# VectorE adds the causal mask within the decay differences, and GpSimd's masking instruction goes

## What was changed

In a `decay` step VectorE issued two subtractions, one for each head, each over the two chunks of the block. Now it issues four scalar_tensor_tensor, one for each head and chunk, each over 128 columns: row minus the column's scalar, plus the mask `tri`. GpSimd no longer takes part in `decay`, and ScalarE's exponential waits for VectorE's last instruction.

```diff
--- before.py
+++ after.py
@@ -428,7 +428,7 @@
         z_stored = [sem("b_zst0"), sem("b_zst1")]
         g_act = sem("b_gact"); g_dve = sem("b_gdve"); g_pe = sem("b_gpe"); g_out = sem("b_gout")
         rows_in = sem("b_rows")
-        diff_done = sem("b_diff"); mask_done = sem("b_mask"); decay_done = sem("b_decay"); dbeta_done = sem("b_dbeta")
+        mask_done = sem("b_mask"); decay_done = sem("b_decay"); dbeta_done = sem("b_dbeta")
         edge_dve = sem("b_edged"); edge_act = sem("b_edgea"); gl_done = sem("b_gl"); qexp = sem("b_qexp"); qd_done = sem("b_qd")
         gram_ready = sem("b_gram"); gram_used = sem("b_gramu")
         v_ready = sem("b_vr"); vb_done = sem("b_vb"); k_ready = sem("b_kr"); kd_done = sem("b_kd")
@@ -588,12 +588,7 @@
                 for i in range(N_IT):
                     g = i - 1
                     for s in plans[i]:
-                        if s[0] == "decay":
-                            b = s[2]
-                            pool.wait_ge(diff_done, 4 * i + b + 1)
-                            x = gams(i, b).rearrange("p a b c -> p (a b) c")
-                            nc.gpsimd.tensor_tensor(x, x, bc(tri[:], 1, 4), ALU.add).then_inc(mask_done, 1)
-                        elif s[0] == "dexp":
+                        if s[0] == "dexp":
 
                             b = s[2]
                             pool.wait_ge(decay_done, 4 * i + b + 1)
@@ -989,11 +984,12 @@
                             elif NT * g + 2 * b:
                                 dve.wait_ge(write_ready, NT * g + 2 * b)
                             for a in range(2):
-                                last = nc.vector.tensor_tensor(
-                                    gams(i, b)[:, :, a, :],
-                                    rows[:, 1, a, 2 * b * P:(2 * b + 2) * P].rearrange("p (c t) -> p c t", c=2),
-                                    bc(cols[:, 2 * b:2 * b + 2, 32 + 2 * i + a], 2, P), ALU.subtract)
-                            last.then_inc(diff_done, 1)
+                                for c in range(2):
+                                    t = 2 * b + c
+                                    last = nc.vector.scalar_tensor_tensor(
+                                        gam[:, slot(i, t), a, :], rows[:, 1, a, t * P:(t + 1) * P],
+                                        cols[:, t, 32 + 2 * i + a:33 + 2 * i + a], tri[:], ALU.subtract, ALU.add)
+                            last.then_inc(mask_done, 1)
                         elif s[0] == "edge":
                             p = s[1]
                             dve.wait_ge(rows_in, 64 * (p + 1))
```

## The program it belongs to

```python
gc = jnp.cumsum(to_chunks(g)[..., 0], axis=-1)
lower = idx[:, None] >= idx[None, :]
decay = jnp.exp(jnp.where(lower, gc[..., :, None] - gc[..., None, :], -jnp.inf))
a_mat = jnp.where(strict, jnp.einsum('bhncd,bhnsd->bhncs', kb, k) * decay, 0.0)
...
qk = jnp.where(lower, jnp.einsum('bhncd,bhnsd->bhncs', q, k) * decay, 0.0)
...
def step(state, inp):
    qd, qkc, uc, wc, kd, gl = inp
    v_new = uc - jnp.einsum('bhcd,bhde->bhce', wc, state)
    o = jnp.einsum('bhcd,bhde->bhce', qd, state) + jnp.einsum('bhcs,bhse->bhce', qkc, v_new)
    state = state * gl[..., None, None] + jnp.einsum('bhcd,bhce->bhde', kd, v_new)
    return state, o
```

## The kernel as it stood

| what | value |
|---|---|
| time, median of 3 | 2214.41 us (2213.15 to 2221.6) |
| profiled execution: its own time, its span | 2219.61 us, 2217.8 us |
| TensorE matmul busy | 2064.5 us (93%) |
| VectorE busy | 1240.3 us (56%) |
| ScalarE busy | 847.0 us (38%) |
| GpSimd busy | 136.7 us (6%) |
| TensorE, VectorE, GpSimd busy in the 100 us from 440 to 540 | 95.49, 78.21, 13.92 us |
| subtractions L992, VectorE, 128x256, 64 of them | 411 to 940 ns, median 420 |
| mask addition L595, GpSimd, 128x512, 32 of them | 41.7 us, mean 1303 ns |
| beta product L605, GpSimd, 128x256, 64 of them | 45.9 us, mean 738 ns |

### Its profile

How to read it: one execution, slowest core, us unless ns; L and a number is a source line. 1 busy time by engine, 2 the same in 40 slices (tenths; PEclk the granted TensorE clock), 3 DMA queues, 4 the chain that set the end, 5 groups by cost and what they waited for, 6 DMA issues and landing times. The chain is left out here.

```text
span 2217.8 us, 29438 instructions
## 1 busy us (share of the span) xinstructions
PE 2064.5 (93%) x11320; PEld 1631.7 (74%) x11320; DVE 1240.3 (56%) x2342; ACT 847.0 (38%) x1361; POOL 136.7 (6%) x114
## 2 busy tenths in 40 slices
PE   4979999998999999979999999999999898999998
PEld 2767878787878778856786787777776676788777
DVE  5867766685769576727625644445353333523453
ACT  3644342544354334127502333434444544500221
POOL 0020202020211111100000000000000000000000
PEclk7989999999999999999999999999999999999999
DMA  7322323232322232337313121120312115211232
GB/s 286 119 64 83 100 66 95 64 94 65 95 68 90 69 98 64 101 111 255 121 43 127 43 86 39 39 96 20 107 36 76 58 67 209 67 57 48 76 114 76
DMA packets 127674, 199.21 MB, mean 90 GB/s; under 512 B 56452, under 2 KB 87940, under 8 KB 126384
## 3 DMA queue, kind: packets, MB, share of 16 engines
q1 hardware_dynamic: 127536, 197.34, 27.3%
HBM read 155.17 MB, written 42.11 MB: 89 GB/s over the span
## 5 line engine op out<-in xcount | busy, mean ns | idle before, releaser
L779 PE MATMUL p_job<-h_hi,w_hi 128*128 128x512 f32 x768 | 324.9, 423 | 10.2 <-DVE kd L1040 6.8
L780 PE MATMUL p_job<-h_lo,w_hi 128*128 128x512 f32 x768 | 305.6, 398 | 0.0
L781 PE MATMUL p_job<-h_hi,w_lo 128*128 128x512 f32 x768 | 305.6, 398 | 0.0
L1630 PE MATMUL m_job<-h_hi,m_hi 128*128 128x512 f32 x576 | 251.0, 436 | 4.6 <-issue 3.9
L1632 PE MATMUL m_job<-h_hi,m_lo 128*128 128x512 f32 x576 | 229.1, 398 | 0.0
L1631 PE MATMUL m_job<-h_lo,m_hi 128*128 128x512 f32 x576 | 227.5, 395 | 0.0
L779 PEld LDWEIGHTS p_job<-h_hi,w_hi 128*128 128x128 f32 x768 | 148.1, 193 | 50.4 <-issue 15.7
L780 PEld LDWEIGHTS p_job<-h_lo,w_hi 128*128 128x128 f32 x768 | 148.6, 193 | 36.4 <-issue 7.9
L781 PEld LDWEIGHTS p_job<-h_hi,w_lo 128*128 128x128 f32 x768 | 148.0, 193 | 32.2
L1630 PEld LDWEIGHTS m_job<-h_hi,m_hi 128*128 128x128 f32 x576 | 110.0, 191 | 50.4 <-issue 31.2
L620 ACT ACTIVATE pre<-p_job 128x512 f32<-128x512 f32 x96 | 56.7, 592 | 199.1 <-PE p_job L781 197.7
(11 more groups left out here) (400 smaller groups left out, 4238.8 us busy)
## 6 DMA issues: line engine op xcount, KB each, us to landing
w_raw<-in_w SPq DMA_DIRECT2D x49, 512.0 KB, 3.7
m_raw<-in_w SPq DMA_DIRECT2D x49, 512.0 KB, 3.9
rows<-grows SPq DMA_DIRECT2D x32, 512.0 KB, 6.6
ada<-in_ada_w SPq DMA_DIRECT2D x8, 1024.0 KB, 7.7
z_scr<-pre SPq DMA_DIRECT2D x16, 512.0 KB, 2.6
o_scr<-oT SPq DMA_DIRECT2D x64, 128.0 KB, 1.8
ob<-o_scr SPq DMA_DIRECT2D x16, 512.0 KB, 3.8
zb<-z_scr SPq DMA_DIRECT2D x16, 512.0 KB, 4.7
```

Source lines behind the costliest of these rows:

```text
L779: nc.tensor.matmul(bank, hi, h_hi[:, k, cut], start=(k == 0), stop=False)
L780: nc.tensor.matmul(bank, hi, h_lo[:, k, cut], start=False, stop=False)
L781: last = nc.tensor.matmul(bank, lo, h_hi[:, k, cut], start=False, stop=(k == KD - 1))
L1630: nc.tensor.matmul(bank, hi, h_hi[:, k, cut], start=(k == 0), stop=False)
```

## Measured

New time over old: 1.0024, so close to no change.

The changed kernel takes 2221.39 us (median of 20 runs, 2215.72 to 2226.44) against 2216.32 us for the kernel before (median of 20, 2210.76 to 2221.6). The ratio is 1.0024, 95% interval 1.0017 to 1.0031: slower by 0.24%, some 5 us.

The account below looks back on a forecast made before the run. The prediction took TensorE to bound the kernel where the change acts (busy 95.5 of 100 us). Its terms, +6.7 + 0.5 - 3.5 = +3.7 us on 2214.41, gave 2218 us, range 2209 to 2228.

Parts of the forecast that it names:

- The sum for the change: Whole kernel: +6.7 us in the recurrence, +0.5 for block 0, -3.5 in iteration 0, giving +3.7 us.
- The waits for Dl: Recurrence, iterations 1 to 7: TensorE's 15 waits at L901, 5.3 us, of 21 places, mean added time is paid nearly in full.
- The size of the step: Decay step, blocks 1 to 3: four instructions hold VectorE 1.0 us instead of 0.68, about 0.32 more, 21 times, 6.7 us.
- What the mask gives back: Recurrence: nobody waited for GpSimd's mask there, so its 41.7 us give nothing back.
- Iteration 0: Without GpSimd's mask the first exponential starts some 2.0 us earlier, the second at least as much; 3.5 us off TensorE's waits.
- Where an added microsecond counts: Where the change acts: only where TensorE waits, at Dl in the recurrence of iterations 1 to 7 and in iteration 0.
- Its own cost: Block 0's decay ahead of the merge copies: two or three such blocks may add 0.5 us.
- Small instructions that don't overlap: Rival at the decay steps: 0.35 us each, 1.39 instead of 0.68, 15 us, iteration 0 winning nothing; about 2229 us; slower: 0.15.
- Slack of VectorE at Dl: Rival at L901: VectorE has slack and iteration 0 returns all 7.3 us of mask waits; 2207 us; chance of faster 0.04.

## Afterwards

### Why the prediction was right, and where its steps missed

The prediction said 2218 us with a range of 2209 to 2228, slower by 0.16% and within half a per cent. Measured were 2221.39 us and 0.24% (0.17 to 0.31) slower. The sum for the change was +3.7 us and the medians differ by 5.1 us; a further 1.9 us of the distance is the base, 2214.41 us as a median of three where twenty runs gave 2216.32. The direction and the place of the loss were right. Two terms were a little off, both toward too small a loss, and two readings behind the sum were wrong: where TensorE waited for Dl, and where an added microsecond counts.

**The main cause.** VectorE's decay step stands between the update of the state and Dl, the right-hand side of the next chunk's solve, in the chunk recurrence, and it now holds VectorE for 1.06 us in place of 0.68. The recurrence waits for all of it: a pair of chunks went from 7.18 to 7.55 us, 21 times in the kernel, and the recurrence of iterations 1 to 7 from 235.7 to 243.6 us. With iteration 0 left as before, the kernel took 0.57% longer instead of 0.24%. With four further instructions of the same kind at this place, the pair of chunks grew by the 1.28 us that they hold VectorE and the kernel by 30.6 us. The same number of such instructions placed where VectorE idles, while TensorE puts the triangular inverse together from its blocks (the merge), left the time as it was (ratio to the kernel before 1.0024 with and without them).

**The waits for Dl.** The prediction took it that the change is paid nearly in full at the 21 decay steps from TensorE's 15 waits for Dl at L901 (5.3 us), "of 21 such places". None of the 15 stands at a decay step: eight are at the first chunk of each pair and seven at the later chunks of the last pair, whose recurrence has no decay steps. What these waits say is therefore nothing about the place that the change makes longer, and that the full price came out all the same was luck in this step. The timeline of the kernel before shows what made it so: at a decay step the product with Dl starts 0.49 us after Dl, as it does in the changed kernel, so Dl already set its start, and TensorE had finished its transposes an estimated 0.07 us earlier, too little for the view of waits to list. With some tenths of a microsecond more of TensorE's own work there, part of the 0.38 us would have been hidden; no run shows this. After the change the 21 decay steps have waits of 0.29 us each, 6.2 us in all, and the other 15 take 5.7 us.

**The size of the step.** The prediction took 0.25 us for each of the four from the spacing of two scalar_tensor_tensor that read PSUM, so 0.32 us more for each step and 6.7 us in all. It is 0.265 us each ((1.14 - 0.346) / 3), 0.38 more for each step and 7.9 us in all. With four plain subtractions over 128 columns, and the mask still on GpSimd, the step took 0.81 us. So 0.14 us of the 0.38 come from cutting two instructions into four and 0.24 us from the heavier instruction. The Trainium skill, "VectorE: DVE Perf Modes", section on the TRN2 errata, gives 58 cycles plus one per element at 0.96 GHz for SBUF to SBUF, by which 128 elements would take an estimated 0.19 us; the plain subtraction at 0.205 us bears this out, and the scalar_tensor_tensor at 0.265 us lies above it. The same section says that many small tiles pay the fixed cost once each, and the run with the cut alone agrees (0.81 us for four in place of 0.68 for two twice as wide).

**What the mask gives back.** The prediction said that GpSimd's 41.7 us of masking are worth nothing in the recurrence. The 41.7 us are the masks of the whole kernel; 21 of the 32, 26.7 us, lie in the recurrence. That they are worth nothing there held: a pair of chunks grew by 0.37 us where VectorE's hold grew by 0.38, with nothing taken off it.

**Iteration 0.** The prediction took 3.5 us off, the first exponential 2.0 us earlier and the second at least as much again. Counted from the first decay difference, block 1's exponential came 1.95 us earlier and block 3's 2.82 us earlier, and the iteration's end (28.91 to 26.09 us) 2.8 us earlier. The second gain was only 0.9 us; VectorE's four instructions for block 3 took 2.11 us there in place of 1.13 while GpSimd ran its product beside them:

```profile
120.44 2.11 DVE L989 SCALAR_TENSOR_TENSOR gam<-rows,cols,tri 128x128 f32<-128x128 f32 x4
```

```profile
120.66 1.48 POOL L600 TENSOR_TENSOR at<-gam,rows 128x256 f32<-128x256 f32 x2 [1.67 <-ACT gam L711]
```

With iteration 0 alone changed the kernel took 2213.02 us, ratio 0.9989 (0.998 to 0.9998). The prediction also took the gain off TensorE's waits, and that is not where it showed: from the first decay difference on they total 4.1 + 7.1 = 11.2 us before and 2.2 + 0.6 + 8.1 = 10.9 us after. ScalarE's chain (exponential, norm, silu, first tap) sets the end of this iteration, which moved by the 2.8 us that its last exponential moved. TensorE ran its slices between the two waits at a higher granted clock after the change, which only made the last wait longer. Windows over those slices, before and after (us, busy times of TensorE, its weight loads, VectorE, ScalarE and GpSimd, then PEclk):

```profile
122.00:131.00 9.00, 8.45 (x27) 6.19 (x28) 2.57 (x4) 5.95 (x9) 4.96 (x6) 0.65 0.01 2
```

```profile
120.00:126.00 6.00, 5.43 (x26) 4.05 (x25) 3.25 (x6) 3.93 (x6) 2.92 (x4) 1.00 0.01 3
```

With iteration 0 alone changed the clock was low between the waits (0.72), the last wait 7.3 us in place of 8.1, and the iteration as short (26.07 us).

**Where an added microsecond counts.** The prediction said that it counts only where TensorE waits, and that this is so in two places. This step failed. With 84 extra VectorE instructions among the small steps of the triangular inverse (the lane steps), where TensorE has projection slices to do and its waits for the norm's square came to 4.3 us, the kernel became 21.7 us slower, and those waits grew to 20.0 us. So a short wait of one engine did not mean that the other had time to spare. It did not harm the forecast, since the change puts nothing there: the decay step of block 0 comes behind the lane steps, ahead of the merge. Its own cost (0.5 us in the sum) can't be told from the clock's steps, though in iterations 3, 5 and 7 the stretch that holds it, from the last lane step to the last scaling of the merge, kept its 26.6 us.

**The rivals.** Small instructions that don't overlap (0.35 us each, 2229 us) are out: they follow each other at 0.265 us. Slack of VectorE at Dl (2207 us) is out, as a pair of chunks took 7.55 us in place of 7.18.

**What stays open.** The halves don't add up: 1.0057 for the recurrence alone and 0.9989 for iteration 0 alone would make 1.0046, and the whole is 1.0024. The trace of the half with the recurrence shows the expected 7.9 us there, and the surplus in stretches outside it. Three of its lane stretches had a mean granted clock of 0.96, against one in the whole change, and they total 3.2 us more. Why this kernel has more of them wasn't settled, nor where all of the surplus comes from.

### What to carry to other kernels

A busy share doesn't tell whether an engine has time to spare: VectorE was 56% busy, and one more microsecond cost one or nothing by its place in the queue. Before work is moved onto an engine, look at what that engine does next in its order: if it starts the next instruction without idle time and another engine waits for that one, the added hold is the price, multiplied by the number of turns of the loop. Freeing an engine that nobody waits for pays nothing, and a fused instruction over half the columns may hold the engine longer than the two wide ones it replaces (here 4 x 0.265 against 2 x 0.34 us).

### What the runs showed of the hardware

- A scalar_tensor_tensor with a per-partition scalar took VectorE about 60 ns longer than a plain tensor_tensor of the same size, at both widths that can be compared: 346 against 285 ns over 128 columns, and 1285 against 1226 ns over 1024 columns in the kernel before (medians; there the plain one writes another type, fp32r).
- The time of the stretches moves in steps. The lane stretch of iteration 5 is 43.26 us at a mean granted clock of 1.00 in the kernel before and 44.80 us at 0.96 in the kernel with only the recurrence changed, with the same 180 matmuls: the part of it that ran at 1.2 GHz in place of 2.4 GHz costs about 1.5 us. That is more than half of what the change gained in iteration 0.
- VectorE and GpSimd held each other up only now and then. In iteration 0 of the changed kernel the four instructions of block 3 took 2.11 us in place of 1.13 beside GpSimd's product, and in the kernel before GpSimd's mask took 2.26 us in place of 1.27 beside VectorE's taps, while in the recurrence it took 1.28 us, its usual time, beside VectorE instructions that read PSUM. The Trainium skill, "SBUF — State Buffer", section "SBUF: two separate sides", says that the two engines share one port pair under an exclusive lock, which a VectorE instruction with two SBUF inputs takes against a GpSimd instruction that reads SBUF; these rows agree with it.
